# Weighted one-hots by one operation per token, and ten expert rows used in an earlier spreading

### What is the reference?

```python
def _peer(xt, p):
    ...
    eid = jnp.take_along_axis(cid, sel, axis=-1).reshape(t, PEER_HEADS * PEER_TOPK)
    gate = jax.nn.softmax(best, axis=-1).reshape(t, PEER_HEADS * PEER_TOPK)
    u = p['peer_u'][eid]
    act = jax.nn.gelu(jnp.einsum('tkd,td->tk', u, xt).astype(F32), approximate=False)
    coef = (gate * act).astype(xt.dtype)
    return jnp.einsum('tk,tkd->td', coef, p['peer_v'][eid])
```

### Which lines change?

The comparison of i1 and its weighing were two operations over four tokens each, with a wait between; now each of the four tokens has one operation that does both. Ten rows of block 3 are used in batches 44, 46, ... 62, in block 2's first spreading, and so the scaling of block 3's tokens (`Xn[0]`, which waits for a broadcast of a gain) stands ahead of that spreading. In the second-half spreading three batches of five use a row, where it was three of four.

```diff
@@ coefficients(half, k, t)
-                        at1 = iota[:, NH1 * half:NH1 * (half + 1)].unsqueeze(1).broadcast_to([P, 4, NH1])
-                        did(v.tensor_tensor(hot1[:, k % 2], at1, lists[:, 0, t:t + 4].unsqueeze(2).broadcast_to([P, 4, NH1]),
-                                            ALU.is_equal))
-                        settle()
-                        v.tensor_tensor(hot1[:, k % 2], hot1[:, k % 2],
-                                        lists[:, 2, t:t + 4].unsqueeze(2).broadcast_to([P, 4, NH1]), ALU.mult).then_inc(s_hot1, 1)
+                        at1 = iota[:, NH1 * half:NH1 * (half + 1)]
+                        for i in range(4):
+                            ins = v.tensor_scalar(hot1[:, k % 2, i, :], at1, lists[:, 0, t + i:t + i + 1],
+                                                  lists[:, 2, t + i:t + i + 1], ALU.is_equal, ALU.mult)
+                        ins.then_inc(s_hot1, 1)
@@ the vector program
                     keys3(0)
+                    v.wait_ge(s_g2b, 16)
+                    did(v.scalar_tensor_tensor(Xn[0], h1[:, 1, :], rstd[:, 3:4], Xn[0], ALU.mult, ALU.mult))
                     v.wait_ge(s_lists, 2)
                     for k, t in batches(0, [1]):
                         coefficients(0, k, t)
+                        if k >= 44 and k % 2 == 0:
+                            use_some(v, 1)
                         if k == 36:
                             pairs3(0)
@@
                         if k == 56:
                             experts3(1)
-                    v.wait_ge(s_g2b, 16)
-                    did(v.scalar_tensor_tensor(Xn[0], h1[:, 1, :], rstd[:, 3:4], Xn[0], ALU.mult, ALU.mult))
-                    settle()
-
                     for head in range(PH - 1):
                         use_some(v, 16)
@@
                     for k, t in batches(1, [0, 1]):
                         coefficients(1, k, t)
-                        if k % 4 < 3:
-                            use_some(v, 1)
+                        if k % 5 < 3:
+                            use_rows(v, min(used[0] + 1, end_of(0, 4)))
                     assert used[0] == end_of(0, 4)
```

### What does the profiler show before the change?

How to read it: one execution, slowest core, us unless ns; L and a number is a source line. 1 busy time by engine, 2 the same in 40 slices (tenths; PEclk the granted TensorE clock), 3 DMA queues, 4 the chain that set the end, 5 groups by cost and what they waited for, 6 DMA issues and landing times. The chain is left out here.

```text
span 4137.4 us, 32028 instructions
## 1 busy us (share of the span) xinstructions
PE 3304.9 (80%) x12191; PEld 2049.3 (50%) x12191; DVE 2639.8 (64%) x3815; ACT 619.1 (15%) x1530; POOL 1474.0 (36%) x868
## 2 busy tenths in 40 slices
PE   8989999988657988889998591114899986899990
PEld 6478874864343333467753371113544446544430
DVE  1350001658997665554567689998767779856668
ACT  2430000112223222100000101223200014200010
POOL 0000000015546555243456336884233222322236
PEclk9989999999779988899998795555799985799995
DMA  5334444459989999899989778996599988899999
GB/s 197 109 115 159 146 160 144 133 226 379 365 310 369 418 417 418 310 349 367 359 336 413 291 295 320 408 413 282 235 419 422 423 357 285 321 424 423 423 423 373
DMA packets 326939, 1317.33 MB, mean 318 GB/s; under 512 B 19541, under 2 KB 155382, under 8 KB 197634
## 3 DMA queue, kind: packets, MB, share of 16 engines
q0 software_dynamic: 124416, 939.58, 56.1%
q1 hardware_dynamic: 201582, 375.35, 25.0%
q10 hardware_dynamic: 788, 0.36, 0.0%
HBM read 1308.38 MB, written 6.83 MB: 318 GB/s over the span
## 5 line engine op out<-in xcount | busy, mean ns | idle before, releaser
L295 POOL DMA_INDIRECT area<-in_peer_u_dram,area x544 | 947.4, 1741 | 1913.3 <-DVE area L1660 882.7
L312 DVE CUSTOM_DVE_ANT_0 area<-area 128x2048 f32<-128x2048 f32 x544 | 1229.7, 2288 | 289.9 <-DMA area<-in_peer_u_dram,area 285.5
L1924 PE MATMUL PS<-area 128*128 128x512 f32 x2048 | 879.3, 592 | 0.0
L318 DVE SCALAR_TENSOR_TENSOR area<-area 128x2048 f32<-128x2048 f32 x288 | 677.0, 2351 | 210.1 <-DMA area<-in_peer_v_dram,area 187.0
L295 POOL DMA_INDIRECT area<-in_peer_v_dram,area x288 | 483.9, 1680 | 674.8 <-DVE area L318 557.4
L1924 PEld LDWEIGHTS PS<-area 128*128 128x128 f32 x2048 | 389.1, 190 | 489.8 <-issue 489.8
L1910 PE MATMUL PS<-area 128*128 128x64 f32 x1024 | 243.0, 425 | 337.3 <-issue 236.2
L1252 PE MATMUL PS<-area 128*128 128x256 f32 (+1 forms) x2048 | 476.9, 395 | 5.0 <-DVE area L1286 5.0
L1252 PEld LDWEIGHTS PS<-area 128*128 128x128 f32 x2048 | 392.1, 192 | 87.5 <-DVE area L1286 5.9
L1910 PEld LDWEIGHTS PS<-area 128*128 128x128 f32 x1024 | 225.8, 329 | 355.6 <-issue 265.3
L1309 DVE TENSOR_TENSOR area<-area,PS 128x256 f32<-128x256 f32 (+1 forms) x32 | 14.0, 437 | 461.8 <-PE PS L1262 461.8
(11 more groups left out here) (311 smaller groups left out, 2707.3 us busy)
## 6 DMA issues: line engine op xcount, KB each, us to landing
area<-in_peer_v_dram SPq DMA_DIRECT2D x128, 1024.0 KB, 9.1
area<-in_w_in_dram SPq DMA_DIRECT2D x56, 2048.0 KB, 8.3
area<-in_w_out_dram SPq DMA_DIRECT2D x16, 2048.0 KB, 11.9
area<-in_peer_wq_dram SPq DMA_DIRECT2D x16, 2048.0 KB, 9.4
area<-in_w_att_up_dram SPq DMA_DIRECT2D x16, 1024.0 KB, 5.3
area<-in_w_lru_up_dram SPq DMA_DIRECT2D x16, 1024.0 KB, 7.9
area<-in_peer_u_dram,area POOLq DMA_INDIRECT x544, 10.3
area<-in_x_prompt_dram SPq DMA_DIRECT2D x8, 1024.0 KB, 7.2
```

The source lines that it names most:

```text
L295: g_.indirect_dma_start(ring[SLOT[c]], None, io[("peer_u", "peer_v")[table]][0], bass.IndirectOffsetOnAxis(ap=slot_col(eid0, eid1, tb, j), ...
L312: v.tensor_tensor_reduce(row, row, Xn[(0, 1, 0, 0, 1)[tb]], 1.0, 0.0, ALU.mult, ALU.add, act).then_inc(s_used, 1)
L318: v.scalar_tensor_tensor(dst, row, act, dst, ALU.mult, ALU.add).then_inc(s_used, 1)
L1924: ins = pe.matmul(PS[:, 4 * b + q, :], spread[i // 32][:, i % 32, P * b:P * (b + 1)], vrows[n % 3][:, 512 * q:512 * (q + 1)], start=False, ...
```

### What were the times without the change?

| what | before |
|---|---|
| median of 3 runs | 4134.37 us (4132.97 to 4136.99) |
| the profiled execution's own time | 4139.16 us |
| its span in the profile | 4137.4 us |
| TensorE (PE) busy | 3304.9 us, 80% |
| VectorE (DVE) busy | 2639.8 us, 64% |
| ScalarE (ACT) busy | 619.1 us, 15% |
| GpSimd (POOL) busy | 1474.0 us, 36% |
| moved by DMA | 1317.33 MB |

### What did the forecast say?

The prediction took the length of the spreadings ahead of the second products to set the end. Second-half spreading -20, block 2's first spreading +9 and block 1's -2 gave -13 us: 4121 us, range 4107 to 4133.

### Faster or slower?

Run time stayed within half a per cent, up by 0.26%.

The kernel after takes 4144.52 us (median of 8 runs, 4139.61 to 4150.54), the kernel before beside it 4134.33 us (8 runs, 4129.79 to 4139.51). The ratio is 1.0026, 95% interval 1.0017 to 1.0034: about 10 us slower. The profiled execution took 4150.54 us with a span of 4148.8 us, 11.4 us more than the span before.

What follows compares the result with a forecast made beforehand.

Steps and rivals of the forecast that it cites:

- the size of the new operation: One-hot of i1, per token: 0.11 to 0.14 us each at 64 elements, four of them 0.44 to 0.56 us.
- the bound: Second-half spreading: moves from VectorE to ScalarE and TensorE, four batches from 11.0 to 9.64 us, 22 us over 64 batches.
- uneven rows: Second-half spreading: rows come unevenly over the batches, so only 20 of the 22 us gain were counted.
- The named costs of using rows in block 2's first spreading: Block 2's first spreading gets longer by scaling, a waiting first row and rows beside keys and experts: +9 us.
- the scaling ahead of it: Scaling of block 3's tokens ahead of block 2's first spreading: costs 2 us.
- the late first row: Block 2's first spreading: block 3's first row, gathered only after batch 41's experts, makes it wait some 3 us.
- two batches with a head's work: Block 2's first spreading, batches 46 and 56: rows in the same batches as keys and experts, some 2 us each.
- The way to a slower end that was named: Block 2's first spreading: ten rows delay every second batch about 2 us, operations no cheaper; 4148 us; slower by over 0.2%: 0.09.
- The 2 us counted for faster operations in block 1's spreading: Block 1's spreading, paced by arriving rows: faster operations give 2 of the 11 us that they save.

### Why was the prediction wrong?

The kernel came out 0.26% slower where 0.3% faster was forecast, and 4144.52 us lies outside the range of 4107 to 4133.

**The step that failed is the size of the new operation, and this is the main cause of the outcome.** The prediction took 0.11 to 0.14 us for each operation per token, 0.44 to 0.56 for four, from two operations on 128 elements that follow each other by 0.14 us. Those shift and mask by a constant; the new one reads its two scalars, i1 and the coefficient, from memory, a value for each partition. With two such operands the distance is 0.22 us and four take 0.90, more than the 0.80 of the pair they replace. With both made constants, and all else as in the changed kernel (the lists of blocks 1 and 2 are then left out of their sums), the distance was 0.10 us, four took 0.41, the second-half spreading fell from 172.9 to 155.4 us and the kernel was 0.36% faster than before (ratio 0.9964, 0.9955 to 0.9974). So the two operands of 512 operations stand for 27 us in the sum of the last five stages (1614.5 us against 1587.3): the difference between a gain and a loss.

The Trainium skill, page "VectorE: DVE Perf Modes", section "The TRN2 errata — SBUF-src ops pay a fixed extra latency per instruction", says that many small tiles pay a fixed cost each and advises 512 elements or more. The traces agree on the fixed cost: operations with constants follow each other by 0.14 us over 128 elements and by 0.10 us over 64, so half the elements take more than half the time. The same section gives (N + 151) / 0.96 ns for an fp32 `tensor_tensor`. An estimate by that formula is 424 ns for 256 elements, and the trace agrees; the median of the weighing in the kernel before (min/median/max in ns) is 424 ns:

```profile
L2053 DVE TENSOR_TENSOR area<-area x128: 424/424/427, 2527.6 to 3563.0; 128x256 f32<-128x256 f32 x128
```

The same page, section "The perf-mode tier table (the rule you actually need)", has fp32 `tensor_scalar` at twice the rate of `tensor_tensor`. An estimate from both sections, if the 151 holds there too, is (32 + 151) / 0.96 = 191 ns for 64 elements, and the trace agrees where the scalars are constants, 187 ns. With two scalars from memory the trace has 309 ns, 118 more than that estimate, and the measurement decides.

**In the second-half spreading the bound was right, and the gain was missed by that size and by what uneven rows cost.** The prediction had ScalarE and TensorE pass 64 batches in 154 us once VectorE is out of the way, and counted -20 us. With constants the stage took 155.4 us, 19.4 less than before. In the changed kernel VectorE needs 5 x 0.60 + 10 x 0.90 + 6 x 2.21 = 25.3 us for ten batches (one-hots of i2, operations on i1, rows). With two pauses of 0.6 and 1.2 us, in which it waits for TensorE, they take 27.2, against 27.5 before: the stage took 172.9 us, 1.9 less. With the rows moved and the old pair of operations the stage took 167.8 us, -7.0; with the new operations and the rows where they were, 180.8, +6.0.

For uneven rows the prediction had counted 2 us in the stage. That was right only with constants: ten batches took 24.4 us, against 24.1 for ScalarE and TensorE alone, and TensorE never waited for VectorE. With the old pair VectorE needs 24.3 us for ten batches, hardly more than those 24.1, and yet they took 26.4: around the batches without a row VectorE pauses for 2.0 us, and behind rows TensorE waits for it. That is 2.3 us lost in ten batches, and the stage took 167.8 us where 154 would have been possible. So even an operation as dear as the pair would have given 7 us and not 20.

**The named costs of using rows in block 2's first spreading were of the right size, and one was missed.** Forecast +9 us: 2 for the scaling ahead of it, 3 for the late first row, 2 each for two batches with a head's work. With the rows moved and the old operations the stage was 8.8 us longer, of which the late row made 3.1, those two batches 1.8 and 2.2, and a third one, not foreseen, 1.7. The scaling falls into the stage ahead, where it held VectorE for 2.3 us and the stage was 2.1 us longer. So the parts that were forecast as 9 us came to 9.2, and with the missed one to 10.9. In the changed kernel the stage was 10.3 us longer.

**The way to a slower end that was named came true in part.** It had +29 us from ten delayed batch pairs against -15. Only four were delayed, and the operations cost 0.10 us a batch more than before. It gave 4148 us, and 4144.52 were measured: near by luck, as neither of its two terms was met (the stage of the delayed batches grew by 10.3 us, and the other gave back 1.9).

**The sum with the measured terms** is +0.8 + 10.3 + 1.3 - 1.9 + 0.1 = +10.6 us (block 1's first spreading, block 2's, first products, second-half spreading, second products), with the 0.8 us that the span after has ahead of these stages 11.4, the difference of the spans. The 2 us counted for faster operations in block 1's spreading had no ground, as the operations are not faster: the stage was 0.8 us longer in the changed kernel, with the scaling of 2.3 us in it. With the new operations alone it was 2.6 us shorter, but VectorE worked 3.5 us longer there and waited 6.2 us less for arriving rows, and why the rows came sooner stays open. Both halves of the change lose: the ratio to the kernel before is 1.0020 (1.0011 to 1.0030) for the operations alone, and 1.0011 (1.0001 to 1.0021) for the moves alone, where the interval hardly leaves out 1 and the stages have 5.0 us.

### What carries over to other kernels?

Price an operation by a row of a trace that has the same form: the same number of tensors, and scalars of the same kind, constant or read from memory. Before one wide operation is cut into narrow ones, multiply their distance by their number; here one pair over 256 elements (0.80 us) beat four over 64 (0.90 us) although it touches each element twice. And work moved into a stage where its engine has pauses is free only in those batches where nothing else of that engine falls and where its data has come: of ten rows moved, six cost nothing and four cost 8.8 us. And where two engines need nearly the same time, work that falls into some batches and not into others makes each wait for the other in turn: here 2.3 us of 26.4.

### What did the runs show of the hardware?

A scalar operand read from memory costs VectorE 0.06 us for each operation and operand at 128 x 64 fp32: durations of 187, 247 and 309 ns with none, one and two. The costs add up and are not hidden behind the operation ahead, as the distances between starts grow just the same, 0.10, 0.16 and 0.22 us.

The wait between the two old operations cost 0.11 us. The second, which waits, followed the first by 0.45 us, a duration of 0.42 and some 0.03 more. What came behind the second, without a wait, followed it by 0.34 us (the row at 3457.54), 0.08 less than its duration:

```profile
3457.20 0.42 DVE L2053 TENSOR_TENSOR area<-area 128x256 f32<-128x256 f32 x1
```

The new operations save this wait, but four of them take 0.90 us where the pair took 0.80 with it.
